# PEER layer: the first 32 gathered V rows are summed on TensorE instead of VectorE, and the gate round moves to row 112

### Which function is being tuned?

```python
def _peer(h, w_q, sub_keys, u_tab, v_tab):
    q = (h @ w_q).reshape(b, s, PEER_HEADS, 2, PEER_KEY_DIM)
    scores = jnp.einsum('bshpd,hpnd->bshpn', q, sub_keys)
    top_s, top_i = lax.top_k(scores, PEER_TOPK)
    ...
    best_s, best_pos = lax.top_k(cand_s, PEER_TOPK)
    expert_idx = jnp.take_along_axis(cand_i, best_pos, axis=-1)
    gates = jax.nn.softmax(best_s.astype(jnp.float32), axis=-1)
    ...
    def block(args):
        xt, it, gt = args
        act = jax.nn.gelu(jnp.einsum('td,ted->te', xt, u_tab[it]), approximate=False)
        return jnp.einsum('te,ted->td', gt * act, v_tab[it])

def reference(...):
    proj = x @ w_in[l]
    a_u, a_v, r_q, r_k, r_v, r_g = jnp.split(proj, IN_SPLITS, axis=-1)
    a_out = _spatial_gating_group(a_u, a_v, sgu_ln_w[l], sgu_ln_b[l], sgu_w_s[l], sgu_b[l])
    r_out = _retention_group(r_q, r_k, r_v, r_g, ret_decay_fwd[l], ret_decay_bwd[l], ret_gn_w[l])
    mixed = jnp.concatenate([a_out, r_out], axis=-1) @ w_out[l]
    h = _layer_norm(DEEPNORM_ALPHA * x + mixed, ln1_w[l], ln1_b[l])
    ffn = _peer(h, peer_w_q[l], peer_sub_keys[l], peer_u[l], peer_v[l])
    x = _layer_norm(DEEPNORM_ALPHA * h + ffn, ln2_w[l], ln2_b[l])
```

### What was edited?

Four-slot diagonals are made by ScalarE: the identity times one column of the weights of a unit. TensorE multiplies each diagonal with the gathered V row (two matmuls of 512 columns) and sums the first 32 rows in PSUM banks 0 and 1. These jobs stand after the query products of tile-head positions 5 to 7 and after the first nine `act` jobs, up to three rows to one job. At row 76 VectorE adds the PSUM sum to the sum in SBUF. The gate round goes from row 84 to row 112, the choices of later units and the gelu jobs move with it, and the buffer for dynamic DMA goes from 8192 to 4096.

```diff
@@ -25,10 +25,14 @@
 EARLY = 4
 EARLY_STEP = 16 * EARLY // GROUPS
 LATE = HALF // 2 - EARLY
-ROUND_ROW = 84
+ROUND_ROW = 112
+PE_ROWS = 32
+QUERY_ROWS = 10
+PAIR_ROWS = 3
+PE_ROWS_ADDED = 76
 FIRST_ROWS = 9
 CHOICES_ROW = 24
-LATER_CHOICES = {ROUND_ROW + 1: 7, ROUND_ROW + 6: 8, ROUND_ROW + 12: 9, ROUND_ROW + 18: 10, ROUND_ROW + 24: 11, ROUND_ROW + 90: 12}
+LATER_CHOICES = {72: 7, 113: 8, 119: 9, 125: 10, 131: 11, 174: 12}
 QUARTER = HALF // 2
 TEAMS = DENSE // 16
 SPREAD = ((1, 0), (1, 1))
@@ -176,19 +180,28 @@
         add(kind, *arg, by="dve" if kind == "outA" or kind == "out" and arg[0] < GATHERED else "act")
     for t in range(GATHERED):
         jobs.append(("scale", (t,), None))
+    def with_rows(rows_, kind, *arg):
+
+        mine = [m for m in rows_ if 0 <= m < PE_ROWS]
+        for m in mine:
+            jobs.append(("diag", (m,), None))
+        add(kind, *arg, by="act")
+        for m in mine:
+            jobs.append(("vrow", (m,), None))
+
     for n in range(PH):
         if n == 4:
             jobs.append(("gelu", (0,), None))
-        add("query", n, 0, by="act")
+        with_rows(range(2 * n - QUERY_ROWS, 2 * n - QUERY_ROWS + 1), "query", n, 0)
         if n:
             add("keys", n - 1, 0, by="act")
-        add("query", n, 1, by="act")
+        with_rows(range(2 * n - QUERY_ROWS + 1, 2 * n - QUERY_ROWS + 2), "query", n, 1)
         if n:
             add("keys", n - 1, 1, by="act")
     add("keys", PH - 1, 0, by="act")
     add("keys", PH - 1, 1, by="act")
 
-    during = {(0, 2): 1, (0, 12): 2, (0, 26): 3, (1, 4): 8, (1, 11): 9, (1, 20): 10}
+    during = {(0, 0): 1, (0, 6): 2, (0, 13): 3, (0, 22): 4, (1, 4): 10, (1, 12): 11, (1, 22): 12}
 
     def dense_first_half(r):
         for n in range(LATE if r == 1 else HALF // 2):
@@ -196,10 +209,14 @@
                 add("team", 1, 1, n, by="act")
                 if n + 1 < TEAMS:
                     jobs.append(("onehot", (1, n + 1), None))
-            add("act", r, n, by="act" if r == 0 else "dve")
+            if r == 0:
+                m = 2 * PH - QUERY_ROWS + PAIR_ROWS * n
+                with_rows(range(m, m + PAIR_ROWS), "act", 0, n)
+            else:
+                add("act", r, n, by="dve")
             if (r, n) in during:
                 jobs.append(("gelu", (during[r, n],), None))
-            if (r, n) == (0, 21):
+            if (r, n) == (0, 15):
                 jobs.append(("gates", (), None))
             if (r, n) == (0, 29):
                 add("selT", 0, by="act")
@@ -224,6 +241,9 @@
         if r == 0:
             jobs.append(("onehot", (0, 0), None))
         for n in range(HALF):
+            if r == 0 and n == QUARTER:
+                for u in range(7, 8):
+                    jobs.append(("gelu", (u,), None))
             if r == 0 and n >= QUARTER + 1 and (n - QUARTER) % 2:
                 m = (n - QUARTER) // 2
                 add("team", 1, 0, m, by="act")
@@ -232,16 +252,17 @@
                     jobs.append(("gelu", (between[m],), None))
             jobs.append(("expert", (r, n), None))
 
-    between = {1: 6, 9: 7}
+    between = {4: 8, 12: 9}
     dense_first_half(0)
     gate_round()
-    dense_second_half(0, range(4, 6))
+    dense_second_half(0, range(5, 7))
     dense_first_half(1)
-    dense_second_half(1, range(11, GUNITS))
+    dense_second_half(1, range(13, GUNITS))
     placed, used, n_front, n_score, n_late = [], [0] * 8, 0, 0, 0
     scoring = late = False
     for i, (kind, arg, by) in enumerate(jobs):
-        if kind in ("split", "norm", "scale", "gelu", "gates", "expert", "onehot", "half", "early", "dnorm"):
+        if kind in ("split", "norm", "scale", "gelu", "gates", "expert", "onehot", "half", "early", "dnorm", "diag",
+                    "vrow"):
             placed.append((kind, arg, by, None, None))
             continue
         if kind == "out" and arg[0] < 2:
@@ -381,6 +402,7 @@
         zstat = sb("zstat", [P, 5, 2])
         zsum, zmean, zvar, zscale, zshift = (zstat[:, k, :] for k in range(5))
         zsq = [pool_mem[:, 4096 + a * D:4096 + (a + 1) * D] for a in range(2)]
+        diag = sb("diag", [P, 4, P])
         iota = sb("iota", [P, NK])
         dec = sb("dec", [P, 10, 2 * HEADS])
         ln_cols = dec[:, 0:2, :]
@@ -449,6 +471,8 @@
         s_u = [sem(f"urow_gathered{s}") for s in range(RING)]
         s_v = [sem(f"vrow_gathered{s}") for s in range(RING)]
         s_dot, s_gel, s_vadd = sem("dots_done"), sem("gelu_ready"), sem("vrows_added")
+        s_wgt, s_diag = sem("row_weights_ready"), sem("weight_diagonal_ready")
+        s_pv, s_pvd = sem("vrow_in_psum"), sem("psum_rows_added")
         s_blk = [sem(f"blocks_loaded{s}") for s in range(DPAIRS)]
         s_vblkd = sem("v_block_used")
         s_chosen, s_off, s_dexp = sem("dense_chosen"), sem("offsets_ready"), sem("dense_exp_ready")
@@ -547,12 +571,12 @@
                     src = v_pairs[(r * HALF + n - HALF) // 2]
                 sp.dma_start(dring[p % DPAIRS], src).then_inc(s_blk[p % DPAIRS], 16)
 
-            for p in range(HALF + EARLY):
+            for p in range(HALF // 2 + EARLY + 8):
                 load_pair(p)
             sp.wait_ge(s_best, PH)
             sp.dma_start(lnp2[:, 0, :], ln2_w[0].partition_broadcast(P)).then_inc(s_ln, 16)
             sp.dma_start(lnp2[:, 1, :], ln2_b[0].partition_broadcast(P)).then_inc(s_ln, 16)
-            for p in range(HALF + EARLY, 2 * HALF):
+            for p in range(HALF // 2 + EARLY + 8, 2 * HALF):
                 load_pair(p)
             for t in range(GATHERED, NT):
                 for half in range(2):
@@ -604,8 +628,10 @@
                 u, e = divmod(n, TOPK)
                 if n == 0:
                     pool.wait_ge(s_wdone, 8)
-                if n >= RING:
-                    pool.wait_ge(s_vadd, n - RING + 1)
+                if RING <= n < PE_ROWS + RING:
+                    pool.wait_ge(s_pv, n - RING + 1)
+                elif n >= RING:
+                    pool.wait_ge(s_vadd, n - RING + 1 - PE_ROWS)
                 nc.gpsimd.indirect_dma_start(vrow[n % RING], None, peer_v2,
                                              bass.IndirectOffsetOnAxis(ap=idx[:, u, e:e + 1], axis=0)
                                              ).then_inc(s_v[n % RING], 16)
@@ -639,6 +665,15 @@
                     A.activation(acc_rows[t], xh[:, t * D:(t + 1) * D], ACT.Copy, scale=ALPHA).then_inc(s_y, 1)
                     continue
                 if kind in ("early", "expert"):
+                    continue
+                if kind == "diag":
+                    m = arg[0]
+                    u, i = divmod(m, TOPK)
+                    act.wait_ge(s_wgt, u + 1)
+                    if m >= 4:
+                        act.wait_ge(s_pv, m - 3)
+                    A.activation(diag[:, m % 4, :], ident[:], ACT.Copy, scale=wgt[:, u % 2, i:i + 1]
+                                 ).then_inc(s_diag, 1)
                     continue
                 if kind == "dnorm":
                     a = arg[0] - GATHERED
@@ -1159,6 +1194,8 @@
                                        op0=ALU.mult, op1=ALU.add, accum_out=dots[:, u % 4, e:e + 1]).then_inc(s_dot, 1)
 
             def weights(u):
+                if 2 <= u < PE_ROWS // TOPK + 2:
+                    dve.wait_ge(s_diag, TOPK * (u - 1))
                 dve.wait_ge(s_exp, u + 1)
                 V.reciprocal(rsum[:, u:u + 1], esum[:, u:u + 1])
                 fence()
@@ -1170,7 +1207,7 @@
             def add_row(n):
                 u, e = divmod(n, TOPK)
                 t = u // PH
-                if n == 0:
+                if n == PE_ROWS:
                     dve.wait_ge(s_y, GATHERED)
                 if e == 0:
                     weights(u)
@@ -1178,6 +1215,12 @@
                 V.scalar_tensor_tensor(acc_rows[t], vrow[n % RING], wgt[:, u % 2, e:e + 1], acc_rows[t],
                                        ALU.mult, ALU.add).then_inc(s_vadd, 1)
                 fence()
+
+            def add_psum_rows():
+
+                dve.wait_ge(s_pv, PE_ROWS)
+                V.tensor_tensor(acc_rows[0], acc[0], acc_rows[0], ALU.add)
+                fence().then_inc(s_pvd, 1)
 
             def both(part, width):
                 return part.unsqueeze(1).broadcast_to([P, 2, width, 4])
@@ -1303,7 +1346,7 @@
                         choose_dense(c - GUNITS)
                 if n == 54:
                     dense_offsets()
-                if n == 67:
+                if n == 73:
                     dense_gates()
                 if n == ROUND_ROW:
                     dve.wait_ge(s_selT, 2)
@@ -1322,8 +1365,13 @@
                     gated_gelu(k)
                 if FIRST_ROWS <= n < ROWS:
                     product_row(n)
-                if n >= LAG:
+                if LAG <= n < LAG + PE_ROWS and n % TOPK == 0:
+                    weights((n - LAG) // TOPK)
+                    fence().then_inc(s_wgt, 1)
+                if n >= LAG + PE_ROWS:
                     add_row(n - LAG)
```

(21 more changed lines are left out.)

### Where does the old version spend its time?

One profiled execution on the slowest core, in us unless ns is written; L12 is line 12 of the kernel. 1 busy time (PEld: TensorE's weight loads), 2 busy tenths in 40 slices (PEclk: granted clock), 3 DMA queues, 4 the chain that ended last, 5 costly groups with the idle time before them and its releaser, 6 DMA issues.

```text
span 1464.4 us, 18719 instructions
## 1 busy us (share of the span) xinstructions
PE 1339.9 (92%) x6450; PEld 946.0 (65%) x6450; DVE 1156.5 (79%) x2505; ACT 394.1 (27%) x804; POOL 664.8 (45%) x548
## 2 busy tenths in 40 slices
PE   8999989799999999989999599999999999999900
PEld 6787755488888888867544255578888844444400
DVE  5836356778888898689889998878999887665788
ACT  5233001412120101169310155556541010000010
POOL 2244111444233245620335565645445575666672
PEclk9999999899999999999999799999999999999965
DMA  6411324686888889981699999999899999999995
GB/s 238 150 59 58 135 96 144 192 268 222 296 301 299 293 316 414 413 319 59 218 391 393 393 393 412 400 359 393 334 357 365 415 413 413 414 413 413 412 353 208
DMA packets 118429, 444.26 MB, mean 303 GB/s; under 512 B 11712, under 2 KB 24512, under 8 KB 101952
## 3 DMA queue, kind: packets, MB, share of 16 engines
q0 software_dynamic: 73728, 268.47, 48.2%
q1 hardware_dynamic: 44032, 173.56, 30.9%
q10 hardware_dynamic: 576, 1.05, 0.2%
HBM read 440.94 MB, written 2.10 MB: 303 GB/s over the span
## 4 chain that ended last, share of the span: by engine, by line
DVE 33%; PE 29%; DMA 15%; POOL 7%; issue 6%; DVEq 5%; ACT 4%; ACTq 1%; SPq 0%
DMA big<-in_peer_v_dram,idx 11%; DVE y L1178 8%; PE ps L1414 7%; DVE big L1157 7%; PE ps L1360 7%; PE ps L1343 6%; POOL big L609 4%; DMA big<-in_peer_u_dram,idx 3%; POOL big L599 3%; PE ps L1507 2%; PE ps L1598 2%; DVE work L1040 2%; ACT wr L659 1%; DVE topi L1039 1%; DVE top L1042 1%
## 5 line engine op out<-in xcount | busy, mean ns | idle before, releaser
L599 POOL DMA_INDIRECT big<-in_peer_u_dram,idx x256 | 309.4, 1209 | 536.5 <-DVE dots L1157 428.1
L1157 DVE CUSTOM_DVE_ANT_0 big<-big,xh 128x1024 f32<-128x1024 f32 x256 | 311.6, 1223 | 62.5 <-DMA big<-in_peer_u_dram,idx 40.1
L1178 DVE SCALAR_TENSOR_TENSOR y<-big,wgt,y 128x1024 f32<-128x1024 f32 x256 | 328.1, 1282 | 40.1 <-DMA big<-in_peer_v_dram,idx 35.5
L609 POOL DMA_INDIRECT big<-in_peer_v_dram,idx x256 | 294.4, 1150 | 106.0 <-issue 67.7
L1414 PE MATMUL ps<-big,pool_mem 128*128 128x512 f32 x512 | 224.3, 593 | 0.0
L1343 PE MATMUL ps<-xT,big 128*128 128x256 f32 x960 | 211.1, 380 | 0.0
L1343 PEld LDWEIGHTS ps<-xT,big 128*128 128x128 f32 x960 | 181.7, 190 | 24.3
L1414 PEld LDWEIGHTS ps<-big,pool_mem 128*128 128x128 f32 x512 | 96.7, 190 | 118.6 <-issue 118.6
L1414 PE MATMUL ps<-y,pool_mem 128*128 128x512 f32 x256 | 114.9, 599 | 0.0
L1414 PE MATMUL ps<-xT,pool_mem 128*128 128x512 f32 x256 | 113.5, 593 | 0.0
L1343 PE MATMUL ps<-xT,y 128*128 128x256 f32 x480 | 106.4, 380 | 0.0
(11 more groups left out here) (249 smaller groups left out, 1544.0 us busy)
## 6 DMA issues: line engine op xcount, KB each, us to landing
big<-u_pairs_dram SPq DMA_DIRECT2D x32, 1024.0 KB, 8.0
big<-v_pairs_dram SPq DMA_DIRECT2D x32, 1024.0 KB, 8.0
y<-u_pairs_dram SPq DMA_DIRECT2D x16, 1024.0 KB, 7.7
xT<-u_pairs_dram SPq DMA_DIRECT2D x16, 1024.0 KB, 7.7
y<-v_pairs_dram SPq DMA_DIRECT2D x16, 1024.0 KB, 7.9
xT<-v_pairs_dram SPq DMA_DIRECT2D x16, 1024.0 KB, 8.1
big<-in_w_in_dram SPq DMA_DIRECT2D x24, 512.0 KB, 5.6
pool_mem<-in_peer_w_q_dram SPq DMA_DIRECT2D x12, 1024.0 KB, 7.5
```

Of the source, the lines that this page charges most:

```text
L599: nc.gpsimd.indirect_dma_start(urow[n % RING], None, peer_u2, bass.IndirectOffsetOnAxis(ap=idx[:, u, e:e + 1], axis=0)).then_inc(s_u[n % R ...
L609: nc.gpsimd.indirect_dma_start(vrow[n % RING], None, peer_v2, bass.IndirectOffsetOnAxis(ap=idx[:, u, e:e + 1], axis=0)).then_inc(s_v[n % R ...
L1157: V.tensor_tensor_reduce(out=urow[n % RING], in0=urow[n % RING], in1=xh[:, u // PH * D:(u // PH + 1) * D], scale=1.0, scalar=0.0, op0=ALU. ...
L1178: V.scalar_tensor_tensor(acc_rows[t], vrow[n % RING], wgt[:, u % 2, e:e + 1], acc_rows[t], ALU.mult, ALU.add).then_inc(s_vadd, 1)
```

### How long did it take before?

| | before |
|---|---|
| median of 3 runs | 1471.32 us (1469.31 to 1473.35) |
| profiled execution | 1466.45 us, span 1464.4 us |
| TensorE busy | 1339.9 us (92%) |
| VectorE busy | 1156.5 us (79%) |
| ScalarE busy | 394.1 us (27%) |
| GpSimd busy | 664.8 us (45%) |
| read from HBM | 440.94 MB, 303 GB/s over the span |

### Faster or slower?

New time over old: 1.0402, so slower.

The changed kernel took 1531.76 us (median of four runs; 1529.1 to 1533.19) against 1472.34 us before on the same chip: a ratio of 1.0402, with a 95% interval of 1.0376 to 1.0428. It is 4% slower. The range of the prediction ended at 1511 us.

What follows compares the result with a forecast made beforehand. TensorE was taken to bound the dense half, with VectorE's closing rows behind it: 1394 + 52 - 5 = 1441 us, plus 10 and 40 makes a 1491 us span, 7 us more in median time; predicted 1497 us, range 1478 to 1511.

Steps and rivals of the forecast that it cites:

- TensorE sets when the dense half ends: Up to the last V product: TensorE works nearly without a break and ends the dense half at 1394 us before the change.
- The added matmuls cost 55 us ahead of the round: Ahead of the gate round: 64 float32 matmuls of 512 columns at 0.86 us each add 55 us to TensorE.
- VectorE arrives at the round at about the same time as TensorE: At the gate round: VectorE, with 28 more U rows and one more choice, keeps pace; round some 52 us later.
- After the round some 5 us come back, as one choice fewer stands there: At the first team product: one choice fewer takes about 5 us from TensorE's wait; products end at about 1441 us.
- The dense variance comes 10 us after the last product, and 40 us of scale, 15 V rows and norm stand behind it: At row 272: VectorE waits for the variance, then 4 us scale, 15 V rows of about 21 us, 15 us norm.
- The sum: Whole kernel: 1394 + 52 - 5 = 1441 us, plus 10 and 40 gives a 1491 us span.
- The V rows gathered ahead of the round need no place later: Before the later round: 112 U and 80 V rows gathered instead of 84 and 52, 29 MB not needed later.

### Why was the prediction wrong: the direction held, the start of the round did not?

The change made the kernel 4.0% slower (1472.3 to 1531.8 us). **The cause is that the gate round starts 83 us later, at 719.3 instead of 636.5 us, on the path of TensorE, which has some 760 us of almost unbroken work from there to its last product, and that the dense result behind that product holds back the closing rows.** Two ways lead into the round, and the change made both longer. Putting the row sums back on VectorE and leaving the round at row 112 took 1531.2 us; keeping the sums on TensorE with the round back at row 84 took 1532.1 us; both changes together took 1531.8 us. With the round at row 84 it started at 697.3 us and the last product ended at 1457.8 us, but 28 more row pairs stood behind the round, and VectorE came to the dense scale only at 1490.0 us: the same loss by another path.

- **TensorE sets when the dense half ends.** This held. From the round's first product to the end of the last one it took 757 us before (636.5 to 1393.8) and 762 us after (719.3 to 1481.8). A round that comes 83 us later moves the last product by 88 us.
- **The added matmuls cost 55 us ahead of the round.** Their size held: 1.72 us a row. The last U block ended 65 us later, since TensorE also waited some 6 us for V rows. They are not the whole reason, though: with half of these matmuls left out the block ended at 692.0 instead of 694.7 us, as TensorE then waited 24.6 us for weights and V rows instead of 6.5 us, and ran at a lower granted clock behind these waits (0.89 instead of 0.93 from 500 to 550 us). Work that is fed by another engine's weights also takes that engine's pace.
- **VectorE arrives at the round at about the same time as TensorE.** This is the step that failed. The prediction put the round some 52 us later, at about 688 us; VectorE reached the round at 716.1 us (633.2 us before), so late that TensorE waited 24.6 us, and the round began at 719.3 us, 31 us past the forecast. Two things kept VectorE, and the prediction had priced neither. It stood 15.8 us at row 73 for the exponentials of the dense gates: these stand in ScalarE's order behind the 16th U block, which the added matmuls had delayed, while VectorE, relieved of its additions, came early. Taking them behind the 12th block brought the round 8.1 us forward and the time to 1524.9 us. The other is rows: from 400 us to the round it waited 40.1 us for gathered rows, where it had waited 13.3 us before; with 413 GB/s moved, a row pair took 3.6 us instead of the 2.6 us of VectorE's own work. With the additions put back on VectorE and the round still at row 112, it waited 13.7 us for rows and none for the gates, and came to the round at 718.9 us: nearly all of the 44 us of additions that the change took from it had gone into waits. The remaining 40 of its 83 us are its added work: 28 more U rows, one more choice of 10 us and the PSUM sum, against four V rows fewer to add. With the round at row 98 and the exponentials behind the 12th block VectorE was there first, the round started at 694.8 us and the kernel took 1508.1 us.
- **After the round some 5 us come back, as one choice fewer stands there.** The wait at the first team product did shrink by 5 us (17.5 to 12.4 us), but 8.2 us of new waits for VectorE's one-hots at later teams (6.0 and 2.2 us) took more than that. The stretch grew by 5 us instead of shrinking by 5.
- **The dense variance comes 10 us after the last product, and 40 us of scale, 15 V rows and norm stand behind it.** The second part held: 40 us (1487.2 to 1527.1). The variance came in 5 us, as ScalarE no longer had a unit's gelu to finish when the products ended. Asking for the scale behind the last row instead took the time to 1511.6 us, and from the dense scale to the end it took 19.7 instead of 39.9 us, so the 15 rows behind it were worth 20 us.
- **The sum.** 31 us at the round, 10 us behind it and 5 us less at the end are the 36 us between the span that was worked out, 1491 us, and the measured 1527.1 us.
- **The V rows gathered ahead of the round need no place later.** This was so: VectorE reached row 272 at 1412.9 us, 12 us earlier than before in spite of the later round, and then stood 74.3 us for the dense variance. With the additions put back on it and the round at row 112 it was there at 1416.5 us and stood 73.3 us, so most of the 12 us came with the later row and not with the additions. The 32 additions and the 29 MB were taken from a path that no longer set the end.

Some 3 us of TensorE's 65 us ahead of the round and 2 us of the stretch behind it are in no wait of the trace; a lower granted clock behind two of the waits accounts for most of them. After the 5.15 us for a V row the granted clock was 0.50 from 515 to 520 us, the lower of its two levels (1.2 GHz): the two matmuls of that row took 3.75 us where those of the row at 509.98 took 1.95, and the U block behind them 7.54 instead of 7.07 us. After the 5.96 us at a later team it was 0.55 from 1070 to 1075 us, and the U block there took 8.67 us where the next took 7.15. What is not settled is the last 1 us or so in each.

### What carries over to other kernels?

Before work is moved from a busy engine to another one, look for the point where the two meet and write down the arrival of each; here, with the sums on TensorE, the giver (VectorE) stood 68 us at a round at row 84 and the taker (TensorE) 25 us at a round at row 112, and neither row was right. An engine that is made faster also reaches its other waits earlier: the order of the third engine, which serves both, has to be moved with it, or the saving is spent standing. And work that is placed behind a wait costs nothing extra while the awaited result comes early, and its full time once it comes late: the dense variance was there 21 us before VectorE asked for it in the kernel before, but 74 us after it asked in the changed one, and the 15 rows placed behind it then cost their 20 us.

### What did the runs show that was not expected?

- Leaving out half of the added matmuls, 27.5 us, in a stage where TensorE was shown as 99% busy (400 to 500 us) moved the end of its last U block by 2.7 us. In that stretch its busy time fell to 80.93 us of 100. Some 18 us of what was freed became longer waits for weights and rows, and part of the rest went to a lower granted clock behind them (a U block of 8.63 instead of 7.07 us). A full engine need not be the one that paces its stage.
- Read with rows from GpSimd and blocks from SyncE together, HBM gave 413 to 414 GB/s to this one core for long stretches, at a DMA share of 1.02. The Trainium skill, "DMA: Bandwidth & Descriptors", section "Where 436 GB/s comes from", puts the ceiling of the ports at 435 GB/s and lets the HBM side bind at about 358, half of what it gives for the two cores of a stack; this program runs on one core, and its rate lies above the second figure, so the measurement decides.
